# Retention chunks of a hybrid backbone layer: two TensorE transposes per chunk become DMA transposes

**Profiler page.** One profiled execution on the slowest core, in us unless ns is written; L12 is line 12 of the kernel. 1 busy time (PEld: TensorE's weight loads), 2 busy tenths in 40 slices (PEclk: granted clock), 3 DMA queues, 4 the chain that ended last, 5 costly groups with the idle time before them and its releaser, 6 DMA issues.

```text
span 914.8 us, 14796 instructions; the slowest of 8 cores (909.3 to 914.8 us)
## 1 busy us (share of the span) xinstructions
PE 822.8 (90%) x4856; PEld 404.2 (44%) x4856; DVE 447.6 (49%) x1057; ACT 390.1 (43%) x678; POOL 317.1 (35%) x337
## 2 busy tenths in 40 slices
PE   0179999989977999998989999999999999999995
PEld 0145455545443445454544444444444444444442
DVE  3457525666766755666624334432454512344435
ACT  3499556688466454546433212222222221122212
POOL 0046325455566444354510122112232243223331
PEclk9999999999998999999999999999999999999998
DMA  8988603930083000002220270444006070034233
GB/s 245 285 260 187 157 7 109 180 105 7 13 138 60 7 4 8 5 6 43 51 42 6 52 134 11 83 92 85 9 1 138 5 180 1 13 107 157 70 115 138
DMA packets 23425, 75.79 MB, mean 83 GB/s; under 512 B 2859, under 2 KB 9131, under 8 KB 21686
## 3 DMA queue, kind: packets, MB, share of 16 engines
q0 software_dynamic: 5328, 27.27, 17.8%
q1 hardware_dynamic: 18022, 47.59, 16.3%
HBM read 93.72 MB, written 8.39 MB: 112 GB/s over the span
## 4 chain that ended last, share of the span: by engine, by line
PE 75%; ACT 7%; DMA 6%; DVE 6%; issue 3%; POOL 1%; SPq 1%; ACTq 0%; DVEq 0%; POOLq 0%
PE P L980 51%; PE P L560 10%; PE P L1245 6%; DMA wt<-ada_w 4%; ACT tm L963 2%; DMA kz<-x 2%; DVE vb L995 2%; PE P L676 2%; PE P L456 1%; ACT st L888 1%; PE P L929 1%; DVE tm L815 1%; PE P L620 1%; PE P L972 1%; PE P L930 1%
## 5 line engine op out<-in xcount | busy, mean ns | idle before, releaser
L980 PE MATMUL P<-xmt,vb 128*128 128x512 bf16 x1280 | 283.1, 379 | 2.7 <-DVE wt L1144 1.8
L980 PEld LDWEIGHTS P<-xmt,vb 128*128 128x128 bf16 x1280 | 124.5, 98 | 152.3 <-issue 3.6
L560 PE MATMUL P<-wt,xmt 128*128 128x512 bf16 x688 | 160.2, 384 | 5.7 <-ACT xmt L482 3.4
L980 PE MATMUL P<-xmt,wt 128*128 128x512 bf16 x512 | 120.8, 384 | 3.2 <-DVE wt L1100 1.8
L1147 POOL TENSOR_TENSOR kz<-tm,wt 128x1024 bf16<-128x1024 f32 x16 | 45.7, 2857 | 161.3 <-DVE wt L1144 161.3
L560 PEld LDWEIGHTS P<-wt,xmt 128*128 128x128 bf16 x688 | 65.2, 99 | 82.1 <-issue 11.2
L980 PEld LDWEIGHTS P<-xmt,wt 128*128 128x128 bf16 x512 | 49.2, 99 | 58.4 <-issue 7.3
L1224 DVE SCALAR_TENSOR_TENSOR tm<-tm,P 128x512 f32<-128x512 f32 x32 | 22.0, 688 | 87.5 <-PE P L980 87.5
L980 PE MATMUL P<-vb,wt 128*128 128x512 bf16 x256 | 58.8, 379 | 4.4 <-DVE vb L995 4.4
L1226 POOL TENSOR_TENSOR st<-st,tm 128x512 bf16<-128x512 bf16 x32 | 39.5, 1236 | 66.1 <-DVE tm L1224 66.1
L1100 DVE TENSOR_TENSOR wt<-P,wt 128x512 f32<-128x512 f32 x32 | 22.2, 692 | 81.6 <-ACT wt L1099 61.8
(11 more groups left out here) (163 smaller groups left out, 1152.9 us busy)
## 6 DMA issues: line engine op xcount, KB each, us to landing
kz<-x SPq DMA_DIRECT2D x24, 512.0 KB, 8.2
wt<-x SPq DMA_DIRECT2D x24, 512.0 KB, 5.1
vb<-w_conv POOLq DMA_DIRECT2D x16, 512.0 KB, 9.7
out<-wt SPq DMA_DIRECT2D x15, 512.0 KB, 3.0
st<-ada_w SPq DMA_DIRECT2D x2, 2048.0 KB, 14.1
wt<-ada_w SPq DMA_DIRECT2D x2, 2048.0 KB, 29.0
vb<-w_mix POOLq DMA_DIRECT2D x8, 512.0 KB, 10.4
cm<-rope SPq DMA_DIRECT2D x33, 64.0 KB, 4.4
```

The costliest lines, as they stand in the source:

```text
L560: ins = e.matmul(pf(bank)[:, 0:wid], lhsT=lhs_x(ch, k), rhs=w[:, k, c0_:c0_ + wid], start=(k == 0), stop=(k == 7))
L980: ins = e.matmul(pf(bank), lhsT=lhs(k), rhs=rhs(k), start=(k == 0), stop=(k == 7))
```

**Timings so far.**

- median of 3 runs: 916.79 us (915.54 to 934.92)
- profiled execution, its own time: 916.38 us
- its span on the slowest core (cores: 909.3 to 914.8): 914.8 us
- granted TensorE clock, mean of the cores: 0.989 to 0.995 of full speed
- busy on the slowest core: PE 822.8 us, DVE 447.6, ACT 390.1, POOL 317.1
- DMA: 75.79 MB, mean 83 GB/s

**Task.**

```
h, bg, cg, za, q, k, v, zb, ga, gb = split(xm @ w_in)
conv_out = dwconv3(cg * h);  y_a = (silu(za) * bg * conv_out) @ w_a
ret   = retention, forward + backward, 8 heads (dk 64, dv 128), chunks of 128 tokens
ret_n = per-head normalisation of ret, times gn_w
y_b   = (silu(zb) * ret_n) @ w_b
x     = rmsnorm(x + g_x * ((sigmoid(ga) * y_a + sigmoid(gb) * y_b) @ w_out))
```

**Modification.** The transposes of `r_qtp(n)` from n = 4 on and of `r_rtp(n)` from n = 3 on leave PE and ACT and become one DMA each, issued by SP, from SBUF to SBUF, 128 x 1024 bf16 (256 KB): 12 of `qfb` to `qdT` and 13 of `retn` to `vb`. The calls stay where they are in the order above, so in SP's list each chunk has a table load, the transpose of `retn` (chunk n - 1), then that of `qfb` (chunk n + 1). Bank 0, which the transposes no longer use from chunk 4 on, joins the rotation as a fourth bank. The four slabs are issued one at the end of each of chunks 12 to 15. The load of `wgb` is issued ahead of that of `wb`.

```diff
@@ next_bank
-            b = 5 + bank_i[0] % 3
+            b = (5, 6, 7, 0)[bank_i[0] % 4]
@@ r_qtp(n)
             i = 1 if n == 0 else 0
+            if n >= 4:
+                P.dma("sp", lambda e: e.dma_start_transpose(out=qdT[n % 2], in_=qfb[i].rearrange("p a b -> p (a b)")),
+                      f"tq{n % 2}", reads=[f"qfb{i}"], writes=[f"qdT{n % 2}"])
+                return
@@ r_rtp(n)
+            if n >= 3:
+                P.dma("sp", lambda e: e.dma_start_transpose(out=vb[:, n, :].rearrange("p (a b) -> p a b", a=8), in_=retn),
+                      "tr", reads=["retn"], writes=[f"v{n}"])
+                return
@@ ahead of the loop
+        wload("wgb", wgb, wgb_d)
         wload("wb", wb, wb_d)
-        wload("wgb", wgb, wgb_d)
@@ end of chunk n
-            if n == 12:
-                for g_ in range(4):
-                    slab_load(g_, wA_d[0, g_])
+            if n >= 12:
+                slab_load(n - 12, wA_d[0, n - 12])
```

**Outcome.** The edit saved 0.74% of the run time.

The changed kernel takes 910.08 us (median), before 918.21 in the same set of runs; the ratio is 0.9926 (95% interval 0.9906 to 0.9945), 6.8 us less, with an interval from 5.0 to 8.6 (disturbed runs count in the medians, not in the ratios or in the means of spans given below). Beside two later experiments it came out at 0.9919 (0.9904 to 0.9933). The forecast was 9.4 us less. In the changed kernel the lines behind the edits have other numbers: scores L912 (before L908), `r_norm` L967 (L963), products L989 (L980), gate product L1004 (L995), power L955 (L951), `hcg`'s last step L1108 (L1100). The DMA transposes are L870 (queries) and L974 (normalised rows).

The account below looks back on a forecast made before the run. PE was taken to bound the kernel, busy for 90% of the span. 7.0 + 0.9 + 1.6 + 1.8 - 1.9 = 9.4 us off the profiled 916.4 gave 907 us, range 901 to 930.

Parts of the forecast that it names:

- likeliest case: Whole kernel: T up to 4.6 us, time 901 to 911 us, given 65%.
- PE's slots, 7.0 us: Chunks 5 to 7, 9 to 11, 13, 14: each gains the 0.88 us of transposes leaving PE, 7.0 us together.
- T = 4: Each DMA transpose: 4 us from source ready to landing, with 1.8 and 14.4 as ends.
- cover of 6.4 us: Each chunk: 6.4 us between queries ready and the scores wanting them, if both transposes of a chunk overlap.
- The 0.42 ahead of the scores: Gap before each group of scores: if it belonged to a removed copy, up to 4.6 us more gained, giving 901.
- Level: Rival, 15%: T from 4.6 to 6, PE-bound chunks gain nothing if transposes run serially; 915 us, up to about 933.
- slower: Rival, 17%: scores wait for the queries' transposes, which become the bound; at T = 8.1, 979 us serial or 932 overlapped.
- Chunk 3 to 4, a loss of 1.9: Start of chunk 4's scores: no fillers cover the queries' DMA, so they start later, a loss of 1.9 us.
- Bank 0, 1.8: First filler behind the loop: a free fourth bank removes its 1.76 us wait, a gain of 1.8 us.
- chunk 15 and the tail, 0.9: Chunk 15 and behind the loop: two groups of transposes leave PE at 0.44 us each, a gain of 0.9.
- Chunks 4, 8 and 12, 1.6: Gate product starts 0.53 us earlier in each, 1.6 us gained; beyond T = 4.7 a loss growing with T.
- Slabs and weights, 0: Spreading the four slabs and loading wgb ahead of wb: no cost or gain; 0.6 us per slab if cover went.

Follow-up runs that it names:

- queries only: Changed kernel with only the queries transposed by DMA, normalised rows left on PE and ScalarE, old three-bank rotation; 0.999 of the kernel before.
- rows only: Changed kernel with only the normalised rows transposed by DMA, queries left on PE and ScalarE, old three-bank rotation; 0.9957 of the kernel before.
- double-transpose run: Changed kernel with each transpose of the queries done twice, the second after the first has landed; 0.9975 of the kernel before.
- three transposes in a row: Changed kernel with each transpose of the queries done three times, one after the other; 1.0381 of the kernel before.
- from chunk 5: Changed kernel with the queries of chunk 4 left on PE and ScalarE, DMAs taking over from chunk 5; 0.9897 of the kernel before.
- three banks: Changed kernel with the old rotation of banks 5, 6 and 7, without bank 0; 0.9942 of the kernel before.
- Reordered and split: Changed kernel with chunk 4's queries on PE, wb product 0 behind zb product 3, forward state's addition between gate product halves; 903.64 us, 0.985 of before.
- the repeat: The changed kernel timed once more, unaltered, beside two other experiments; 910.06 us, 0.9919 of the kernel before.

**Why the prediction was right, and where its terms were off.**

The time lies in the range, the direction and the likeliest case are right, and the bound is where it was put. By its steps, against the kernel before on the same four cores:

- **PE's slots, 7.0 us.** Measured 14.31 to 13.42 and 15.12 to 14.24: 0.89 in eight chunks, 7.1. Shown by queries only and rows only, 0.45 each.
- **T = 4.** The median is 3.1 to 3.2 from issue, some 3.3 from source. That 4 lay so close is partly luck: it was the slower of two transfers of another kind, and no row of before bore on transposing. One T for every chunk was wrong: the rows of chunk 8 took 4.0 to 5.3. SP is held 1.22 us by a transpose; in chunk 12 the second is issued before the first has landed and both take 3.0 to 3.1, so they overlap. The cover of 6.4 us held in the double-transpose run. The 0.42 ahead of the scores stayed, so the further chance in it fell. Level and slower were rivals of T alone, and fall with it; three transposes in a row show what they would have been.
- **Chunk 3 to 4, a loss of 1.9.** With the T measured it is 1.1 (9.0 to 10.1, the mean of the four cores), and going from chunk 5 gets it back.
- **Bank 0, 1.8, and chunk 15 and the tail, 0.9.** The wait of 1.76 is gone in the changed kernel and back with three banks. From the scores of chunk 15 to the end it is 2.7 to 2.8 shorter on cores 0, 3 and 4, as forecast, but 1.2 on core 7, the slowest; the mean of all eight cores is 2.0.
- **Chunks 4, 8 and 12, 1.6.** This is the term that was mis-sized. Chunk 12 gained 0.92, more than 0.53. But chunk 8 became 0.4 to 0.6 shorter on two cores and 1.4 to 1.5 longer on the two others, chunk 4 moved by -0.7 to +0.8. On average of the four, chunk 4 lost 0.2 and chunk 8 lost 0.5: the three together gave 0.2. In chunk 8 two things cost time. The rows landed late, so the gate product waited for them, up to 1.3 us and 0.5 on the mean of eight cores; the loss that the prediction set beyond T = 4.7 came on the three cores above it. And I had sent the 0.88 into PE's wait at no cost: behind waits of 2.14, 2.15 and 2.57 us the clock was at the lower level on three cores, up to 1.7 us for one product, 0.6 on the mean. The wait alone does not decide that: on core 1 one of 3.05 us passed without it. In the kernel with three banks two cores have no packet of the instruction queue beside the rows of chunk 8; there they land in 3.05 and the chunk lasts 16.06, 0.6 less than before, as the sum had it. Reordered and split, where PE no longer waits for the gate product, has no slow product there, though its rows of chunk 8 land after 4.0 to 4.8 us.
- **Slabs and weights, 0.** Undoing them leaves the time as it is, within 1 us. Four slabs at once do reach the scores of three cores, by 0.55 to 1.02 us.

The terms as measured make 7.1 + 0.2 + 2.4 - 1.1 = 8.6 us (2.4 is the mean of the four tails). The timed 6.8, with an interval up to 8.6, is of the slowest core, and the cores enter the loop anywhere from 251 to 259 us in these kernels. With the mean of all eight cores for every term the sum is 8.2; in the set of the repeat the mean of the cores' spans fell by 8.1 us and the slowest core's by 7.4, as the cores lie further apart than before (7.2 us against 6.5).

Of the two pages weighed, the Trainium skill's "VectorE: DVE Perf Modes", section "The three transpose paths", led to an estimate of 10.5 us for a transfer, its figure taken eight times in sequence; it lands in 3.1. The Trainium skill's "Advanced Engine Details and Errata", section "X-Bar Transpose (TRN2)", has such DMAs as fast as regular ones; here it is 3.1 against 2.3 for the same bytes.

**What to carry to other kernels.**

An engine that is the bound gains what leaves its list, here 0.45 us for each group of eight transposes, if the replacement's latency is shorter than the work that already lies between source and use: read that cover off the timeline and test it by doing the transfer twice. Where no work covers it (chunk 3), the same edit loses. Where the engine waits for another one anyway (chunks 4, 8, 12), it gains only what the other one starts earlier, 0.92 in chunk 12 and nothing in chunk 8 on average. A median landing time hides the one transfer that matters: look up the landing at each place where something waits for it, on every core. Then move the consumer behind other work, and look at what the engines beside it do in the new order.

**What was not expected of the hardware.**

- In nine kernels, eight cores each, 790 transposing DMAs had no packet of the instruction queues or of GpSimd's DMA queue beside them: all landed in 3.01 to 3.28 us. Beside a 16 KB packet of the queue "q8 instruction", without one of GpSimd's, the median of 454 is 4.03 and the longest 5.90. No run moved that packet on purpose; that it is the cause rests on cores that run the same chunk of the same kernel with and without it (rows only and three banks, chunk 8).
- After a wait of PE of 2.15 us in a loop otherwise full, the granted clock fell (0.91 over the stretch) and the next product took 3.55 us instead of 1.89; after 1.67 us in chunk 12 it did not. The same kernel does it on some cores and not on others, and once not after 3.05 us.
- A GpSimd instruction of 1.6 us lasted 7.85 beside VectorE's addition and gate product, and 1.64 when four gate instructions came ahead of the addition and the power started before them.
- A transposing DMA holds SP for 1.22 us, a plain copy of the same bytes for 0.46.
